# A mixture-of-experts loop: gate and up tiles multiplied one after the other, with the column halves of each on the two partition halves

## What was changed

Gate and up units are now multiplied one after the other, and each is waited for and released by itself. The 512-column halves of a unit (g) go to the two partition halves, gate to bank 0 and up to bank 1. The activation chain then works on 128 partitions x 512 columns: one sigmoid and two products, the second of which reads the up results from PSUM, so that the copy `ups` and the semaphore `gu_ok` are gone. Four transposes of 128 x 128 take the place of eight of 64 x 128, and `att` is indexed to match.

```diff
-        sgt = t("sgt", [SLOT, FE])
-        ups = t("ups", [SLOT, FE])
-        att = t("att", [P, FT, SLOT])
+        sgt = t("sgt", [P, FE // 2])
+        att = t("att", [P, FT // 2, 2, SLOT])
...
-                earlier(pe, gu_ok, b)
                 for q in range(4):
-                    for u in (2 * q, 2 * q + 1):
+                    for c in range(2):
+                        u = 2 * q + c
                         pe.wait_ge(ld_e[u % 6], 32 * b + 16 * (u // 6) + 16)
-                    for k in range(4):
-                        for c in range(2):
+                        for k in range(4):
                             for g in range(2):
                                 m = nc.tensor.matmul(PS[C * g:C * g + C, c, :], xt[:, 4 * q + k, :],
-                                                     unit(2 * q + g, FE)[:, k, 512 * c:512 * c + 512],
+                                                     unit(u, FE)[:, k, 512 * g:512 * g + 512],
                                                      start=(q == 0 and k == 0), stop=(q == 3 and k == 3),
                                                      skip_group_check=True)
-                                if k == 3 and c == 1:
-                                    m.then_inc(used[(2 * q + g) % 6], 1)
-                        if 1 <= 4 * q + k <= NBK and h == 0 and not isinstance(j, int):
-                            send_back(j, 4 * q + k - 1)
+                            if k == 3:
+                                m.then_inc(used[u % 6], 1)
+                            step = 4 * q + 2 * c + k // 2
+                            if k % 2 and 1 <= step <= NBK and h == 0 and not isinstance(j, int):
+                                send_back(j, step - 1)
...
-                for f in range(FT):
-                    m = nc.tensor.transpose(PS[:, 3, f * SLOT:(f + 1) * SLOT],
-                                            sgt[:, 256 * (f // 2) + f % 2:256 * (f // 2) + 256:2], ident[0:SLOT, 0:SLOT])
+                for f in range(FT // 2):
+                    m = nc.tensor.transpose(PS[:, 3, f * P:(f + 1) * P],
+                                            sgt[:, 256 * (f // 2) + f % 2:256 * (f // 2) + 256:2], ident[:, :])
...
-                            m = nc.tensor.matmul(PS[C * (c % 2):C * (c % 2) + C, 4 + c // 2, :], att[:, 2 * q + k, :],
+                            m = nc.tensor.matmul(PS[C * (c % 2):C * (c % 2) + C, 4 + c // 2, :],
+                                                 att[:, 2 * (q % 2) + k, q // 2, :],
...
-                nc.scalar.activation(sgt[:, :], PS[0:C, 0:2, :].rearrange("p c n -> p (c n)"), ACT.Sigmoid
-                                     ).then_inc(up_ev, 1)
-                nc.scalar.copy(ups[:, :], PS[C:P, 0:2, :].rearrange("p c n -> p (c n)")).then_inc(up_ev, 1)
+                nc.scalar.activation(sgt[:, :], PS[:, 0, :], ACT.Sigmoid).then_inc(up_ev, 1)
...
-                nc.vector.tensor_tensor(sgt[:, :], sgt[:, :], PS[0:C, 0:2, :].rearrange("p c n -> p (c n)"), ALU.mult
-                                        ).then_inc(act_ev, 1)
-                ve.wait_ge(up_ev, 2 * b + 2)
+                nc.vector.tensor_tensor(sgt[:, :], sgt[:, :], PS[:, 0, :], ALU.mult).then_inc(act_ev, 1)
                 ve.wait_ge(act_ev, 2 * b + 1)
-                ve.sem_inc(gu_ok, 1)
-                nc.vector.tensor_tensor(sgt[:, :], sgt[:, :], ups[:, :], ALU.mult).then_inc(act_ev, 1)
+                nc.vector.tensor_tensor(sgt[:, :], sgt[:, :], PS[:, 1, :], ALU.mult).then_inc(act_ev, 1)
```

More of the change, by code:

```diff
@@ L1425, in phase_mix @@
                                 "s_fin y_out t_gt gt_ev t_gm gm_ev gm_ev2 rz gs_ok h_ev2 hs_ev t_sh sh_ev").split())
-    (pick_ok, t_pk, xs_ev, t_xt, xt_ev, act_ev, up_ev, gu_ok, t_at, at_ev, dn_ev, pw_ok, t_pw, pw_ev, t_sc, sc_ev,
+    (pick_ok, t_pk, xs_ev, t_xt, xt_ev, act_ev, up_ev, t_at, at_ev, dn_ev, pw_ok, t_pw, pw_ev, t_sc, sc_ev,
      x_ok, p2, w_own, sq_ok, f_own, fin_own, yg_ok, xd_ok, xs0_ev, xt0_ev) = (
-        sem("e_" + n) for n in ("pick_ok t_pk xs_ev t_xt xt_ev act_ev up_ev gu_ok t_at at_ev dn_ev pw_ok t_pw pw_ev "
+        sem("e_" + n) for n in ("pick_ok t_pk xs_ev t_xt xt_ev act_ev up_ev t_at at_ev dn_ev pw_ok t_pw pw_ev "
                                 "t_sc sc_ev x_ok p2 w_own sq_ok f_own fin_own yg_ok xd_ok xs0_ev xt0_ev").split())
@@ L2087, in experts @@
                 earlier(act, t_at, b)
-                nc.scalar.activation(sgt[:, :], PS[0:C, 0:2, :].rearrange("p c n -> p (c n)"), ACT.Sigmoid
-                                     ).then_inc(up_ev, 1)
-                nc.scalar.copy(ups[:, :], PS[C:P, 0:2, :].rearrange("p c n -> p (c n)")).then_inc(up_ev, 1)
+                nc.scalar.activation(sgt[:, :], PS[:, 0, :], ACT.Sigmoid).then_inc(up_ev, 1)
                 gather_out(b + 1)
                 act.wait_ge(t_at, b + 1)
-                nc.scalar.copy(att[:, :, :].rearrange("p f s -> p (f s)"), PS[:, 3, :]).then_inc(at_ev, 1)
+                nc.scalar.copy(att[:, :, :, :].rearrange("p f g s -> p (f g s)"), PS[:, 3, :]).then_inc(at_ev, 1)
                 act.wait_ge(t_pw, b + 1)
@@ L2150, in experts @@
                         gated(j, r)
-                ve.wait_ge(up_ev, 2 * b + 1)
-                nc.vector.tensor_tensor(sgt[:, :], sgt[:, :], PS[0:C, 0:2, :].rearrange("p c n -> p (c n)"), ALU.mult
-                                        ).then_inc(act_ev, 1)
-                ve.wait_ge(up_ev, 2 * b + 2)
+                ve.wait_ge(up_ev, b + 1)
+                nc.vector.tensor_tensor(sgt[:, :], sgt[:, :], PS[:, 0, :], ALU.mult).then_inc(act_ev, 1)
                 ve.wait_ge(act_ev, 2 * b + 1)
-                ve.sem_inc(gu_ok, 1)
-                nc.vector.tensor_tensor(sgt[:, :], sgt[:, :], ups[:, :], ALU.mult).then_inc(act_ev, 1)
+                nc.vector.tensor_tensor(sgt[:, :], sgt[:, :], PS[:, 1, :], ALU.mult).then_inc(act_ev, 1)
                 turned(b + 1)
```

## What the kernel has to compute

```python
def run_block(args):
    toks, e = args
    xb = h[toks]
    act = jax.nn.silu(xb @ w_gate[e]) * (xb @ w_up[e])
    return act @ w_down[e]
```

## The kernel as it stood

| what | value |
|---|---|
| median of three runs | 1835.69 us (1834.87 to 1836.92) |
| the profiled execution's own time | 1837.43 us |
| its span | 1835.6 us |
| TensorE busy | 1733.9 us (94%) |
| VectorE, ScalarE busy | 526.8 us, 326.3 us |
| gate and up matmuls (L2014) | 493.7 us, idle before them 26.2 us, 25.4 of it for up units |
| down matmuls (L2047) | 227.5 us, no idle time before them |
| activation: L2088, L2153, each x16 | 16.3 us on ScalarE, 19.4 us on VectorE |

### One profiled run, no edit

How to read it: one execution, slowest core, us unless ns; L and a number is a source line. 1 busy time by engine, 2 the same in 40 slices (tenths; PEclk the granted TensorE clock), 3 DMA queues, 4 the chain that set the end, 5 groups by cost and what they waited for, 6 DMA issues and landing times.

```text
span 1835.6 us, 27859 instructions
## 1 busy us (share of the span) xinstructions
PE 1733.9 (94%) x11137; PEld 923.1 (50%) x11137; DVE 526.8 (29%) x1224; ACT 326.3 (18%) x696; POOL 307.6 (17%) x475
## 2 busy tenths in 40 slices
PE   4789999999999999998989999999999999999996
PEld 1357666666666666764433543534535345353342
DVE  1225145545655451115102112012111121111204
ACT  2001123323333231004100100010101101011003
POOL 0020012202222011000101304013031040220401
PEclk9899999999999999998999999999999999999998
DMA  9985278656776565830799999999999999999993
GB/s 305 406 311 153 73 216 252 199 178 222 219 239 205 182 190 147 292 108 28 320 428 428 427 427 428 428 428 421 429 429 428 428 425 430 428 428 428 428 428 135
DMA packets 173848, 573.95 MB, mean 313 GB/s; under 512 B 11811, under 2 KB 103293, under 8 KB 148227
## 3 DMA queue, kind: packets, MB, share of 16 engines
q1 hardware_dynamic: 169582, 563.93, 79.1%
q0 software_dynamic: 3040, 5.90, 1.1%
q10 hardware_dynamic: 1175, 3.40, 0.7%
HBM read 567.78 MB, written 5.65 MB: 312 GB/s over the span
## 4 chain that ended last, share of the span: by engine, by line
PE 43%; DMA 7%; ACT 1%; issue 0%; DVE 0%; SPq 0%; DVEq 0%; ACTq 0%
PE PS L2014 19%; PE PS L2047 12%; DMA ring<-in_w_up 7%; PE PS L1450 5%; PE PS L2001 4%; PE PS L1991 1%; PE PS L2037 1%; PE PS L2072 1%; ACT xs L2082 0%; DVE x L2189 0%; ACT xs L2081 0%; SPq L1439 0%; DVE x L2207 0%; DVEq L1936 0%; ACT ysb L2099 0%
## 5 line engine op out<-in xcount | busy, mean ns | idle before, releaser
L2014 PE MATMUL PS<-ring,xt 128*64 128x512 f32 x2048 | 493.7, 605 | 26.2 <-DMA ring<-in_w_up 25.4
L2014 PEld LDWEIGHTS PS<-ring,xt 128*64 128x64 f32 x2048 | 194.1, 138 | 292.1 <-issue 251.3
L2047 PE MATMUL PS<-ring,att 128*64 128x512 f32 x1024 | 227.5, 593 | 0.0
L770 PE MATMUL PS<-ring 128*64 128x320 f32 (+1 forms) x1134 | 218.5, 436 | 3.5 <-DMA ring<-in_w_in 2.8
L2247 POOL TENSOR_TENSOR x<-x,tmp 128x512 f32<-128x512 f32 (+1 forms) x84 | 106.3, 1265 | 600.1 <-DVE tmp L2142 600.1
L2047 PEld LDWEIGHTS PS<-ring,att 128*64 128x64 f32 x1024 | 116.8, 137 | 95.6 <-issue 58.3
L2153 DVE TENSOR_TENSOR sgt<-sgt,PS 64x1024 f32<-64x1024 f32 x16 | 19.4, 1213 | 426.2 <-ACT sgt L2088 426.2
L2142 DVE TENSOR_TENSOR tmp<-PS,catT 128x512 f32<-128x512 f32 (+1 forms) x84 | 57.9, 689 | 277.4 <-PE PS L2001 277.4
L770 PEld LDWEIGHTS PS<-ring 128*64 128x64 f32 (+1 forms) x1134 | 96.3, 148 | 45.3 <-issue 10.7
L2088 ACT ACTIVATE sgt<-PS 64x1024 f32<-64x1024 f32 x16 | 16.3, 1017 | 538.3 <-PE PS L2014 538.3
L1450 PE MATMUL PS<-h,pick 128*64 128x512 f32 x408 | 107.6, 603 | 2.5 <-DVE pick L1462 2.5
(11 more groups left out here) (476 smaller groups left out, 1845.5 us busy)
## 6 DMA issues: line engine op xcount, KB each, us to landing
ring<-in_w_up SPq DMA_DIRECT2D x64, 2048.0 KB, 16.3
ring<-in_w_gate SPq DMA_DIRECT2D x64, 2048.0 KB, 12.5
ring<-in_w_down SPq DMA_DIRECT2D x64, 2048.0 KB, 15.8
ring<-in_w_ada SPq DMA_DIRECT2D x43, 2048.0 KB, 11.0
ring<-in_w_in SPq DMA_DIRECT2D x28, 1024.0 KB, 8.2
ring<-in_w_out SPq DMA_DIRECT2D x16, 1024.0 KB, 9.8
catT<-in_w_ada SPq DMA_DIRECT2D x5, 2048.0 KB, 11.5
ring<-in_w_in SPq DMA_DIRECT2D x1, 3072.0 KB, 20.6
```

Source lines behind the costliest of these rows:

```text
L770: m = nc.tensor.matmul(PS[r, j, 0:T], wbuf[:, j, k, r], hT[:, k, :], start=(k == 0), stop=(k == KT - 1), skip_group_check=True)
L2014: m = nc.tensor.matmul(PS[C * g:C * g + C, c, :], xt[:, 4 * q + k, :], unit(2 * q + g, FE)[:, k, 512 * c:512 * c + 512], start=(q == 0 and ...
L2047: m = nc.tensor.matmul(PS[C * (c % 2):C * (c % 2) + C, 4 + c // 2, :], att[:, 2 * q + k, :], unit(u, D)[:, k, 512 * c:512 * c + 512], star ...
```

## On the chip

Change in run time: -0.58%.

| what | before | after |
|---|---|---|
| median of five runs | 1834.87 us (1831.48 to 1836.92) | 1823.64 us (1822.59 to 1826.63) |
| ratio of the times | 1 | 0.9942, 95% interval 0.9928 to 0.9957 |
| span of the profiled execution | 1835.6 us | 1821.9 us |
| gate and up matmuls, busy | 493.7 us | 489.7 us |
| activation, one sigmoid and the first product (mean of one) | 1017 ns and 1213 ns | 597 ns and 687 ns |

The ratio stands for 10.6 us, with an interval of 7.9 to 13.2 us.

The account below looks back on a forecast made before the run. The prediction took the expert loop's weight stream, at 428 GB/s, as the limit, with time to gain only at its two ends. 3.2 + 4.2 = 7.4 us off 1835.7 gave 1828.3 us, range 1825.5 to 1831.5.

Parts of the forecast that it names:

- the middle of the loop: Expert loop, 900 to 1770 us: DMA always busy at 428 GB/s, so a shorter chain or saved transpose buys nothing alone.
- The front: Start of the loop's weight stream: gate tile released 14 instructions earlier, moving every later landing 3.2 us earlier.
- The back: End of weight stream: 16 instead of 32 instructions after last up tile, worth 3.6 to 5.3 us, taken as 4.2.
- The slower way: Gate and up matmuls: at 0.26 us instead of 0.22, TensorE gains 80 us, time near 1885 us; chance of slower 0.04.
- the sum: Whole kernel: 3.2 us at the stream's start plus 4.2 at its end, 7.4 us off 1835.7, so 1828.3 us.

## Afterwards

### Why the prediction was right in its mechanism and missed the size

**The main cause.** The change gains by its handshake: TensorE waits for each 2 MB unit by itself and gives its slot back by itself. With all of the change kept but that (both units of a quarter waited for and released together) the kernel took 1835.37 us, 1.0000 times the time before (0.9990 to 1.0011), so that the rest of the change moves the time by no more than some 2 us. With only the wait by unit it took 1828.57 us, by the ratio of 0.9969 5.7 us less than before; with only the release by unit 1831.57 us, by the ratio of 0.9984 2.9 us less. The whole change took 1823.64 us, 10.6 us less by the ratio of 0.9942 (0.9928 to 0.9957), and 1822.89 us when it was run again, 11.7 us less by the ratio of 0.9936 (0.9923 to 0.9949). The two parts, 2.9 + 5.7 = 8.6 us, are most of this; in the traces the remainder lies ahead of the loop, and its cause stays open (last paragraph of this section).

**That the middle of the loop buys nothing: right.** The weight stream moves 428 GB/s from 900 to 1770 us before and after. The sigmoid fell from 1017 to 597 ns and the product behind it from 1213 to 687 ns, four transposes took the place of eight, and the kernel that has all this with the old handshake took 1.0000 times the time before. In the kernel before, the transposes had already stood without idle time (0.0 us) behind the gather that covers the activations.

**The front, forecast at 3.2 us: right in kind and size.** The queue of loads stands still until TensorE gives back its first slot. With the release after 16 instead of 30 instructions the first load of the loop starts on average 5.6 us after the loop's first matmul instead of 8.8, and the last up unit comes 2.9 us closer to it, each as the mean of five traces against five. Single traces scatter by up to 1.5 us around their mean, because the loop's first instructions run at the low clock in some executions: in one the first 36 instructions took 7.95 us (granted clock 1.00 from 868 to 874 us), in another the first 34 took 10.23 (0.57).

**The back, forecast at 4.2 us: right in kind, 4.9 us measured.** Behind the last up unit 16 instructions are left instead of 32. All four traces with the wait by unit show 3.48 us from there to the last gather; the six that wait by pairs show 6.9 us (three) or 8.6 us (three), the latter with the start of the stretch at the low clock. On average that is 7.74 - 3.48 = 4.3 us, the size of the forecast. The forecast had taken a low clock after the change as possible; it did not occur in any of the four, whose wait in front is 1.2 us instead of 2.2 or 2.7. The other 0.6 us are luck as far as shown: in two of the four, the first eight instructions of the final return ran in 3.64 us rather than 5.34, also by the clock, and in the other two, which wait by unit as well, they did not.

**The slower way, eight successive instructions into one bank at 0.26 us: it did not happen.** A unit's 16 instructions took 3.65 us, 0.228 us each, where 32 took 7.09 us, 0.222 each. (By its own terms, 1835.7 + 80 - 26, this way would have ended near 1890 us rather than the 1885 given.) What keeps the pace is the layout: with the same order on the old layout, where a unit's instructions all go to one partition half, each took 0.34 to 0.46 us, the gate and up products 768.7 us instead of 489.7, and the kernel 2074.52 us. So the half of the change that buys no time by itself is what makes the other half possible; the prediction, which looked at the bank, did not see that. The kernel with the slow order changes the bank with every matmul and keeps the half, so it is the half that counts. "TensorEngine Tiling (Array Packing)" of the Trainium skill states, under "Key Properties", that different tiles can load weights and multiply in parallel; the paces of the two kernels agree, 0.23 us an instruction with the halves in turn against 0.34 to 0.46 with one half at a time.

**The step that failed: the sum, "3.2 + 4.2 = 7.4 us off 1835.7", with all ahead of the loop taken as fixed.** The forecast of 1828.3 us was 4.7 us above the 1823.64 measured. The two terms were well sized: 2.9 + 4.9 = 7.8 us in the traces, 0.4 more than forecast, and 2.9 + 5.7 = 8.6 us in the times. The 1835.7 us were the median of three runs, and 23 later ones had a median of 1834.92, 0.8 us less. The largest part of the miss, 3.6 us as the mean of the traces, is that the kernel came to its loop earlier, a term that the sum put at nothing: at 866.95 and 868.73 us in two traces of the change, at 873.08 and 873.26 in two of the kernel before, through code that is the same in both and runs ahead of everything that was changed. There the granted clock was 0.50, the lower of the two levels (1.2 GHz), from 836 to 848 us before, and 1.00 (2.4 GHz) after, with the same transposes at 0.69 us a pair before and 0.44 after.

Why the clock differed there stays open. All four traces of this layout with the wait by unit had the full clock there, and of six with the wait by pairs one had; the kernel with the new order on the old layout, which waits by unit too, had the low one (0.72 on average from 826 to 850 us, as before). The two exceptions show that the full clock doesn't need the wait by unit, nor the wait by unit bring it. The times don't settle it either: the change measured 10.6 and 11.7 us, more than its two parts, but with eight increments of a semaphore that nobody waits for added behind each gather 8.1 us (ratio 0.9956, 0.9939 to 0.9974, four runs), although that trace had the full clock as well. So the traces may have fallen so by chance, or some other trait of the changed program may have a share. The range was built from the two terms alone and left out that executions of one kernel spread over almost 7 us (1831.44 to 1838.12 in 23 runs).

### What to carry to other kernels

Where a stream of loads through a ring sets the time, look at its two ends: what releases the first slot, and how much work stands behind the last landing; a finer handshake shortens both, here by 2.9 and 4.9 us in the traces, while an activation chain 1.5 us shorter in every block (1017 + 1213 + 1218 ns against 597 + 687 + 686) moved the time by nothing that could be seen (within some 2 us). Before tiles are reordered so that one operand at a time is worked off, see which partition halves successive matmuls write: here the order took 1823.64 us with the halves in turn and 2074.52 us without. And a gain of a few microseconds read from one pair of traces should be divided at the edge of the changed code first: here 4.5 us of 13.7 lay ahead of it.

### What the runs showed of the hardware that was not expected

- Matmuls of 128 x 64 weights that stay on one partition half ran at 0.46 us an instruction where other products stood behind every eight of them and at 0.34 us where none did (0.23 us with the halves in turn). Why the blocks without other products lose less is not shown.
- The low clock moved rather than vanished: in the first trace of before it was 0.50 from 836 to 848 us and 1.00 from 852 to 858; in that of after 1.00 and then 0.56 from 852 to 858 and 0.57 from 868 to 874. An earlier arrival at the loop can so be partly paid back in its first instructions: in the kernel that waits by pairs, releases by units and has the eight increments added, the loop started at 869.02 us with the clock at 0.50 until 874, its first 16 instructions took 6.34 us, and the last up unit still came at 1772.04, only 1.2 us before that of the same kernel without the increments, whose loop had started at 872.31.
- A wait of 2.7 us for a pair of units was followed by 32 instructions in 7.09 us at some places and 8.78 at others, in one and the same kernel; behind the waits of 1.2 us for a single unit, 16 took 3.65 us.
